# Splitting weights one buffer ahead, reading the gates first, and two output-projection tiles in two passes over chunks

## The chip, the cores and the metric

The kernel runs on one core of a Trainium2 chip. The metric is the device time of one execution in microseconds, and the time of a kernel is the median of its runs.

## The reference, cut to what matters

The program is four transformer layers on a sequence of 256 tokens with 1,024 features, batch 1, in float32. Each layer is a mixer followed by a gated feed-forward block (FFN), each with a norm in front, a norm behind and a residual sum. The first two layers also modulate their norms by a vector `c`.

```python
# layer 0: mixer_ab = compressed + selected + windowed attention (gated), and windowed attention with sinks
# layer 1: mixer_cd = block attention, and stick-breaking attention (no softmax)
y = jnp.concatenate([o_1, o_2], axis=-1) @ w_out          # every mixer ends in an output projection
x = x + gate * rms_norm(y, w)
# layers 2, 3: hybrid_mixer = dilated attention (with rope) and gated linear attention:
z = g_low @ gla_w_gate_up + gla_b_gate                    # the "gates": 16 columns of the input projection
log_alpha = jax.nn.log_sigmoid(z) / GLA_TAU
mixed = jnp.concatenate([a_out, g_out], axis=-1); m = mixed @ w_out
# FFN of every layer: (silu(h @ w_gate) * (h @ w_up)) @ w_down, inner width 2816
```

## The kernel before, in words

Activations lie transposed (features on partitions, 256 tokens along the free axis), in 8 chunks of 128 features. Every large product is made in three passes: weights and activations are each split into a high part (`wh`, `HH`) and the remainder (`wl`, `HL`), and `mm3` (L597 to L599) issues high x high, high x low and low x high into one PSUM bank.

The weights are read in a fixed list of tiles of up to 128 x 2048 numbers. SyncE loads tile i into `raw[i % 4]`. ScalarE makes the high part (`split_high`, L1165) and VectorE the remainder (`split_low`, L1611). Both write one of three buffers (`SPL = 3`), so tile k is split only when TensorE is done with tile k - 3. Each engine runs one written-out order; `next_tile` marks the start of a tile on an engine and splits up to two tiles ahead of it (`AHEAD = 3`), at that place in the engine's order. A tile of two 128-column blocks is 48 matmuls of 256 columns.

`s` counts the eight half layers: even ones are mixers (0 AB, 2 CD, 4 and 6 hybrids), odd ones FFNs. Generators keep the order: `weave` takes one step of a main generator (attention, stick-breaking, decays) and then one item of a filler (projections); `drain` runs the rest of one. `filled(f, 2)` goes on with single dummy matmuls (`spare`) once the filler is empty. On VectorE, `with_side` adds half a dot product of the modulation (L1641) after each step.

- `residual` (VectorE) ends a half layer: per chunk it scales Y, adds it to X and makes the low part of the next half layer's input. After chunk 6 it splits the third tile of the next half layer; at the end it splits the fourth. `scaled_h` is ScalarE's part. TensorE runs the first two tiles of the next half layer chunk by chunk with it.
- `ffn`: for each of 22 tiles VectorE reads two PSUM banks (gate, up), ScalarE takes the SiLU, VectorE multiplies, ScalarE and VectorE make high and low parts of the product.
- `hybrid`: the five gated-linear inputs (GQ 2, GK 2, GL 1: the gates) are read in the order GQ, GK, GL, then the rope tables are scaled (`COS`, `SIN`). `decays` starts with a matmul on GL and goes through some 30 short instructions on VectorE and ScalarE; `fill1` gives TensorE projections meanwhile, at the steps in `DECAY_FILL`.
- `transposed` turns the attention outputs O into chunks of `HH` and `HL`: TensorE transposes, ScalarE copies, VectorE subtracts. `o_ready` says which attention results a chunk needs. Then `out_proj` runs four tiles one after the other, the first one chunk by chunk.

Of the kernel before, what the change touches and what calls it, by code (L numbers as in the profile page):

```python
# [12 lines left out]
ALU = mybir.AluOpType  # L13
# [4 lines left out]
KC = 8  # L18
# [7 lines left out]
AHEAD = 3  # L26
# [180 lines left out]
STICK_OUT = (0, 2, 1, 3)  # L207

# [31 lines left out]
def build(nc, wall, xin, vecs, consts, onehot, sinks, table, gup, crow, out, scratch):  # L240
# [3 lines left out]
    with ctx:  # L244
# [336 lines left out]

        def exp_ln_tables(e):
            e.add_instruction(mybir.InstLoadActFuncSet(
                name=e.bass.get_next_instruction_name(), ins=[], outs=[], act_func_set_id=EXP_LN_SET))

        def tensor(e):
# [134 lines left out]
            def out_proj(s, m, ks=range(KC)):  # L721
                for t in range(4):
                    k, h, l = split_tile("T")
                    b = t % 4
                    claim(b)
                    q.wait_ge(s_lo, k + 1)
                    two = (b, 5 if t == 3 else b)
                    claim(two[1])
                    parts = [(128, 1024 * c, banks[two[c]][:, 256 * c:256 * c + 256]) for c in range(2)]
                    if t == 0:  # L730
                        blocks2_first(parts, h, l, lambda kc: (s_ol, 8 * m + list(ks).index(kc) + 1), ks)
                    else:
                        blocks2(parts, h, l)
# [134 lines left out]
            def mixer_ab(s):  # L868
# [65 lines left out]
                def fill():  # L934
                    yield from proj_T(0, AB_T[AB_PRE:AB_Q], AB_PRE, (2, 3))
                    yield from proj_M(0, AB_M[1:], 1, (3,))
                    gates()
                    yield
                    yield from compress()
                    yield from proj_T(0, AB_T[AB_Q:], AB_Q, (2, 3))  # L940
                    yield from compressed()

                f = fill()
                weave(attend(ab_steps(), 0), filled(f, 2))
                drain(f)
                drain(transposed(0))
                out_proj(s, 0)

            def mixer_cd(s):
# [50 lines left out]
                def fill():  # L1000
                    yield from proj_T(1, CD_T[CD_Q:CD_Q + 2], CD_Q, (2,))
                    yield from proj_M(1, CD_M[1:2], 1, (2,))
                    yield from proj_T(1, CD_T[CD_Q + 2:], CD_Q + 2, (2,))
                    yield from proj_M(1, CD_M[2:], 2, (2,))

                f = fill()
                weave(stick(), filled(f, 2))
                drain(f)
                drain(transposed(1, range(4), (4, 5, 6, 2)))
                out_proj(s, 1, (0, 1, 2, 3) + tuple(4 + c for c in STICK_OUT))  # L1010

            def hybrid(s, layer):
                m = 2 + layer
                two = []
                for b in range(2):
                    k, h, l = split_tile("T")
                    claim(b)
                    q.wait_ge(s_lo, k + 1)
                    rel[b] = [(s_tq, GLA_T * layer + 2 * b + 2)]
                    two.append((banks[b], h, l))  # L1020
# [18 lines left out]
                rel[2].append((s_tq, GLA_T * layer + GLA_T))  # L1039

                def decays():
                    for p in range(2):
                        claim(1)
                        q.wait_ge(s_tq, GLA_T * layer + GLA_T)
# [69 lines left out]
                f = fill1()  # L1114
                weave(decays(), now_and_then(f, DECAY_FILL))
# [5 lines left out]
                drain(transposed(m, range(4), n0=4))  # L1121
                out_proj(s, m, (4, 5, 6, 7, 0, 1, 2, 3))
# [26 lines left out]
        def scalar(e):  # L1149
# [99 lines left out]
            def out_proj(s):  # L1249
                for t in range(4):  # L1250
                    k = next_tile()
                    for m in (2 * t, 2 * t + 1):
                        if m < KC - 1:
                            q.wait_ge(s_y, 8 * s + m + 1)
                            square(2 * s + 1, m, Y[:, m, :])
                        else:
                            q.wait_ge(s_grp, GRP_END[k])
                            square(2 * s + 1, m, banks[5][:, 256:512])

            def ffn(s):  # L1260
# [6 lines left out]
                for j in range(FC):  # L1267
                    next_tile()
# [56 lines left out]
            def mixer_ab():  # L1325
# [45 lines left out]
                def fill():  # L1371
# [6 lines left out]
                    yield from compressed()  # L1378

# [6 lines left out]
                weave(attend(ab_steps(), 0, after), f)  # L1386
                drain(f)
                drain(transposed(0))
                out_proj(0)

            def mixer_cd(s):
# [43 lines left out]
                def fill():  # L1435
                    yield from proj_T(CD_T[CD_Q:CD_Q + 2], CD_Q, take, (2,))
                    yield from proj_M(CD_M[1:2], 1, take_m, (2,))
                    yield from proj_T(CD_T[CD_Q + 2:], CD_Q + 2, take, (2,))
                    yield from proj_M(CD_M[2:], 2, take_m, (2,))

# [3 lines left out]
                drain(transposed(1, range(4), (4, 5, 6, 2)))  # L1444
# [7 lines left out]
            def hybrid(s, layer):  # L1452
# [17 lines left out]
                q.wait_ge(s_grp, GRP_END[k])  # L1470
                take(5, banks[2][:, 256:512]).then_inc(s_take, 1)
# [85 lines left out]
                f = fill1()  # L1557
                weave(decays(), now_and_then(f, DECAY_FILL))
# [5 lines left out]
                drain(transposed(m, range(4), n0=4, scale_of=out_norm))  # L1564
# [35 lines left out]
        def vector(e):  # L1600
# [141 lines left out]
            def residual(s):  # L1742
# [21 lines left out]
                if scaled:  # L1764
                    added(0, own.n)
                    for c in range(1, KC):
# [47 lines left out]
            def out_proj(s):  # L1814
                for t in range(3):
                    k = next_tile()
                    q.wait_ge(s_grp, GRP_END[k])
                    for c in range(2):
                        e.tensor_copy(Y[:, 2 * t + c, :], banks[t][:, 256 * c:256 * c + 256]).then_inc(s_y, 1)
                    for c in range(2):  # L1820
                        add_square(s, 2 * t + c)
                k = next_tile()
                q.wait_ge(s_grp, GRP_END[k] - 1)
                e.tensor_copy(Y[:, 6, :], banks[3][:, 0:256]).then_inc(s_y, 1)
# [3 lines left out]
                e.tensor_copy(Y[:, 7, :], banks[5][:, 256:512]).then_inc(s_y, 1)  # L1828

            def ffn(s):  # L1830
# [8 lines left out]
                for j in range(FC):  # L1839
# [10 lines left out]
                    tt(v[:, 0:n], up[:, 0:n], RSX[:, 0:n], ALU.mult).then_inc(s_us, 1)  # L1850
                    next_tile()
# [6 lines left out]
                    background()  # L1858
# [74 lines left out]
            def mixer_ab(s):  # L1933
# [111 lines left out]
                def fill():  # L2045
# [6 lines left out]
                    yield from compressed()  # L2052

# [32 lines left out]
                weave(attend(ab_steps(), 0, after), with_side(f))  # L2086
                at.hold = False
                drain(f)
                drain(transposed(0))
                out_proj(s)  # L2090

            def mixer_cd(s):
# [35 lines left out]
                def fill():  # L2128
# [3 lines left out]
                    yield from proj_M(CD_M[2:])  # L2132

# [3 lines left out]
                drain(transposed(1, range(4), (4, 5, 6, 2)))  # L2137
# [3 lines left out]
                out_proj(s)  # L2141

            def hybrid(s, layer):
# [6 lines left out]
                for n in range(GLA_T):  # L2150
                    o, dst = banks[n // 2][:, 256 * (n % 2):256 * (n % 2) + 256], (hy.GQ, hy.GK)[n // 2 % 2][:, n % 2, :]
                    q.wait_ge(s_grp, GRP_END[k0[n // 2]])
# [4 lines left out]
                    else:  # L2157
                        q.wait_ge(s_take, TAKEN[m, "T", 5])
                        t = tt(hy.GL[:, :], o[0:16, :], RS[0:16, :], ALU.mult)
                    t.then_inc(s_tq, 1)  # L2160
                tt(hy.COS, cosT, RS[:, :], ALU.mult).then_inc(s_dve, 1)
                tt(hy.SIN, sinT, RS[:, :], ALU.mult).then_inc(s_dve, 1)
                own.up()
                own.up()
# [105 lines left out]
                def fill1():  # L2270
# [4 lines left out]
                    yield next(first)  # L2275
                    after_own()
# [21 lines left out]
                f = fill1()  # L2298
                weave(decays(), now_and_then(f, DECAY_FILL))
# [5 lines left out]
                drain(transposed(m, range(4), n0=4, scale_of=out_norm))  # L2305
                out_proj(s)
# [223 lines left out]
```

## Time and profile before

| | |
|---|---|
| median of 3 runs | 1466.99 us (1464.31 to 1469.38) |
| profiled execution: its own time, its span | 1467.17 us, 1465.4 us |
| TensorE busy | 1339.6 us (91%) |
| VectorE busy | 975.2 us (67%) |
| ScalarE busy | 653.1 us (45%) |
| mean granted TensorE clock | 0.961 |

"Busy" is the share of the span in which an engine executes; matmuls overlap, so TensorE's busy time holds no single price of a matmul. The clock is given as a share of 2.4 GHz: 1.00 is that level and 0.50 is 1.2 GHz.

### The profile page before, as it was taken

To read this page: it belongs to the slowest core of one execution; us is meant where nothing else is said; L and a number is where in the kernel's file an instruction comes from. 1 tells how busy PE (TensorE), PEld (TensorE's weight loads), DVE (VectorE), ACT (ScalarE), POOL (GpSimd) and SP (SyncE) were. 2 spreads that over 40 slices of the span, in tenths; PEclk is the share of its full clock that TensorE was granted. 3 is DMA by queue.
4 is the path that set the end of the run, shared out by engine and by line. 5 is a ranking of instruction groups with operands and counts; after the bars stand their busy time and mean duration, and the time that the engine had idled before them with its cause. 6 is when DMAs were issued, how large, how long until landed. Compare 5 with 4: busy or idle time off the path is not lost.

```text
span 1465.4 us, 24840 instructions
## 1 busy us (share of the span) xinstructions
PE 1339.6 (91%) x10456; PEld 1278.9 (87%) x10456; DVE 975.2 (67%) x1648; ACT 653.1 (45%) x1016; POOL 23.1 (2%) x48
## 2 busy tenths in 40 slices
PE   2899799999989998999998889999998898999996
PEld 1788598999988887999998779899997897899996
DVE  5567968886576678666567476766557655776654
ACT  1444345444444445445344454544434354444442
POOL 0000000000000000000000000000000000000000
PEclk9878799999999999999999999999999999999998
DMA  9836436767546552544543322444453232345451
GB/s 381 310 130 259 173 115 242 272 250 253 205 152 237 201 201 90 198 173 148 198 173 133 128 89 116 144 194 163 172 208 145 103 117 93 129 177 182 148 197 50
DMA packets 41195, 258.24 MB, mean 176 GB/s; under 512 B 4587, under 2 KB 6795, under 8 KB 16508
## 3 DMA queue, kind: packets, MB, share of 16 engines
q1 hardware_dynamic: 34320, 211.53, 38.9%
q0 software_dynamic: 5856, 42.21, 7.9%
q10 hardware_dynamic: 908, 2.91, 0.5%
q8 instruction: 83, 1.36, 0.3%
q14 instruction: 28, 0.23, 0.0%
HBM read 255.29 MB, written 1.08 MB: 175 GB/s over the span
## 4 chain that ended last, share of the span: by engine, by line
PE 66%; DVE 16%; ACT 11%; issue 5%; DMA 2%; SPq 0%; DVEq 0%; ACTq 0%
PE bank L597 20%; PE bank L599 19%; PE bank L598 19%; DVE t L1611 8%; PE bank L602 6%; ACT t L1165 4%; DVE t L1614 3%; DVE t L1641 3%; DMA t<-wall 2%; ACT t L1174 2%; ACT t L1312 1%; DVE t L1904 1%; PE bank L848 1%; PE bank L818 1%; DVE t L1919 1%
## 5 line engine op out<-in xcount | busy, mean ns | idle before, releaser
L597 PE MATMUL bank<-t 128*128 128x256 f32 (+3 forms) x2864 | 823.4, 287 | 20.5 <-DVE t L1611 10.6
L599 PE MATMUL bank<-t 128*128 128x256 f32 (+3 forms) x2864 | 814.7, 284 | 0.0
L598 PE MATMUL bank<-t 128*128 128x256 f32 (+3 forms) x2864 | 814.0, 284 | 0.0
L1611 DVE TENSOR_TENSOR t<-t 128x256 f32<-128x256 f32 (+9 forms) x589 | 588.2, 1012 | 228.2 <-ACT t L1165 163.0
L597 PEld LDWEIGHTS bank<-t 128*128 128x128 f32 x2864 | 547.4, 191 | 29.2 <-issue 24.6
L598 PEld LDWEIGHTS bank<-t 128*128 128x128 f32 x2864 | 548.5, 192 | 0.8
L599 PEld LDWEIGHTS bank<-t 128*128 128x128 f32 x2864 | 547.9, 191 | 0.3
L1165 ACT ACTIVATE t<-t 128x2048 fp32r<-128x2048 f32 (+3 forms) x213 | 364.4, 1712 | 51.1 <-PE bank L599 46.2
L602 PE MATMUL bank<-t 128*128 128x256 f32 (+8 forms) x1658 | 267.4, 325 | 77.1 <-DMA t<-consts 24.8
L602 PEld LDWEIGHTS bank<-t 128*128 128x128 f32 (+2 forms) x1658 | 210.9, 194 | 112.3 <-DMA t<-consts 24.8
L1174 ACT ACTIVATE t<-t 128x256 fp32r<-128x256 f32 (+1 forms) x138 | 61.6, 446 | 289.2 <-DVE t L1611 168.6
L1611 DVE TENSOR_TENSOR t<-bank,t 128x256 f32<-128x256 f32 (+7 forms) x240 | 103.1, 440 | 101.5 <-PE bank L599 92.1
L1641 DVE CUSTOM_DVE_ANT_0 t<-t 128x1024 f32<-128x1024 f32 x96 | 116.0, 1219 | 22.0 <-DMA t<-wall 11.6
L1614 DVE SCALAR_TENSOR_TENSOR t<-t 128x256 f32<-128x256 f32 (+3 forms) x216 | 99.5, 474 | 33.3 <-ACT t L1174 13.5
L1183 ACT ACTIVATE t<-t 128x256 f32<-128x256 f32 x72 | 29.0, 418 | 166.5 <-DVE t L1870 70.4
L1312 ACT ACTIVATE t<-t 128x128 f32<-128x128 f32 (+1 forms) x96 | 42.9, 448 | 75.2 <-DVE t L1904 73.5
L1174 ACT ACTIVATE t<-bank 128x256 f32<-128x256 f32 (+3 forms) x100 | 33.2, 364 | 55.0 <-PE bank L599 26.2
L1904 DVE CUSTOM_DVE_ANT_0 t<-bank,t 128x128 f32<-128x128 f32 (+1 forms) x96 | 31.3, 363 | 21.8 <-PE bank L602 21.8
L848 PE MATMUL bank<-t 128*128 128x128 f32 x144 | 29.3, 318 | 5.2 <-DVE t L1919 3.6
L1870 DVE COPY t<-bank 128x256 f32<-128x256 f32 x32 | 13.6, 424 | 30.7 <-PE bank L599 22.0
L848 PEld LDWEIGHTS bank<-t 128*128 128x128 f32 x144 | 17.0, 155 | 18.0 <-DVE t L1919 6.0
L1174 ACT ACTIVATE t<-bank,t 128x256 f32<-128x256 f32 (+1 forms) x40 | 17.2, 468 | 27.3 <-PE bank L599 23.2
(85 smaller groups left out, 286.9 us busy)
## 6 DMA issues: line engine op xcount, KB each, us to landing
t<-wall SPq DMA_DIRECT2D x150, 1024.0 KB, 4.8
t<-wall SPq DMA_DIRECT2D x64, 704.0 KB, 3.9
t<-wall POOLq DMA_DIRECT2D x40, 1024.0 KB, 6.0
t<-wall SPq DMA_DIRECT2D x6, 512.0 KB, 3.6
t<-scratch SPq DMA_DIRECT2D x1, 2048.0 KB, 9.8
t<-wall SPq DMA_DIRECT2D x2, 576.0 KB, 3.6
t<-xin ACTq DMA_DIRECT2D x1, 1024.0 KB, 9.8
out<-t SPq DMA_DIRECT2D x1, 1024.0 KB, 3.9
```

The costliest lines, as they stand in the source:

```text
L597: e.matmul(out, lh, rh, start=first, stop=False, skip_group_check=True)
L598: e.matmul(out, lh, rl, start=False, stop=False, skip_group_check=True)
L599: return e.matmul(out, ll, rh, start=False, stop=last, skip_group_check=True)
L602: return e.matmul(out, l, r, start=start, stop=stop, skip_group_check=True)
L848: t = e.transpose(banks[6][:, 128 * k:128 * k + 128], P.p[j % 3][:, 128 * k:128 * k + 128], ident)
L1165: e.activation(wh[k % SPL][:, 0:n], raw[i % RAW][:, 0:n], ACT.Copy).then_inc(s_hi, 1)
L1174: return e.activation(dst, src, ACT.Copy, **how)
L1312: e.activation(P.p[i % 3][:, h * a.K:h * a.K + a.K], P.s[i % 2][:, h * a.K:h * a.K + a.K], ACT.Exp, scale=-1.0, bias=nm, accum_out=a.sum[h ...
L1611: return e.tensor_tensor(out, a, b, op)
L1614: return e.scalar_tensor_tensor(out=out, in0=a, scalar=scalar, in1=b, op0=op0, op1=op1)
L1641: t = e.tensor_tensor_reduce(out=w, in0=w, in1=CB[:, :], scale=1.0, scalar=0.0, op0=ALU.mult, op1=ALU.add, accum_out=MODP[:, 2 * n + c:2 * ...
L1904: e.tensor_tensor_reduce(out=P.s[i % 2][:, hs], in0=banks[score_bank(m, i, h)][:, 0:a.K], in1=a.bias[h], scale=-1.0, scalar=a.start[h], op ...
```

## The change

Five things move; no arithmetic of the result is added or left out.

1. Splits a buffer ahead: in an FFN both engines split tile j + 3 (for j = 0 also j + 4) when tile j is done, before SiLU and product; in `residual` the third tile's split comes after all eight sums, and a hybrid's fifth tile is split there too. The side product moves ahead of the split.
2. Gates read first: a hybrid's VectorE reads GL first, then GK, GQ; `COS` and `SIN` are made later, inside the filler. TensorE, ScalarE and VectorE take one filler item before the decays start.
3. `out_first`: the first two output tiles are run together, chunk by chunk, in two passes: four chunks early, four when the other half of the attention is ready. In a hybrid the first pass stands between the attention and the last transposes; in AB and CD the transposes of chunks 0 to 3 and the first pass become items of the filler.
4. In AB the filler gives two items per step from step 18 on (`quicker`), and the dummy matmuls of AB and of the stick-breaking part are gone.
5. VectorE reads all four results of the two tiles, then splits the fourth tile, then sums squares; ScalarE splits it ahead of its squares.

```diff
+            def out_first(s, m, ks):
+                two = []
+                for t in range(2):
+                    k, h, l = split_tile("T")
+                    b = OUT_BANK[m][t]
+                    claim(b)
+                    q.wait_ge(s_lo, k + 1)
+                    rel[b] = [(s_y, 8 * s + 2 * t + 2)]
+                    two.append((b, h, l))
+                for n, kc in enumerate(ks):
+                    q.wait_ge(s_ol, 8 * m + n + 1)
+                    for b, h, l in two:
+                        for c in range(2):
...
+                            t = mm3(banks[b][:, 256 * c:256 * c + 256], h[:, a], l[:, a], HH[:, kc, :], HL[:, kc, :],
+                                    n == 0 and c == 0, n == KC - 1)
+                    yield
@@ AB, all engines @@
+                    yield from transposed(0, range(4), (2, 3))
+                    for _ in range(4):
+                        next(early)
+                        yield
-                weave(attend(ab_steps(), 0), filled(f, 2))
+                weave(attend(ab_steps(), 0), quicker(f, 18))
-                drain(transposed(0))
+                drain(transposed(0, range(4, 8), (4, 5, 6, 7), 4), early)
@@ CD @@
+                    yield from quicker(transposed(1, range(4), (7, 2)), 0, 2)
+                    for _ in range(4):
+                        next(early)
+                        yield
-                weave(stick(), filled(f, 2))
+                weave(stick(), f)
@@ hybrid @@
                 f = fill1()
+                next(f)
                 weave(decays(), now_and_then(f, DECAY_FILL))
...
-                drain(transposed(m, range(4), n0=4))
-                out_proj(s, m, (4, 5, 6, 7, 0, 1, 2, 3))
+                early = out_first(s, m, (4, 5, 6, 7, 0, 1, 2, 3))
+                for _ in range(4):
+                    next(early)
+                drain(transposed(m, range(4), (4, 5, 6, 1), 4), early)
+                out_proj(s, m)
@@ ScalarE: scaled_h, ffn @@
-                split_high(at.tile + AHEAD)
+                split_high(at.tile + AHEAD + (s % 2 == 0))
                 for j in range(FC):
+                    split_high(at.tile + AHEAD + (j == 0))
                     next_tile()
@@ VectorE: residual, ffn, hybrid @@
-                        if c == KC - 2:
-                            split_low(at.tile + AHEAD - 1)
+                    split_low(at.tile + AHEAD - 1)
                     low(KC - 1)
                     add_x_squares(n)
-                    split_low(at.tile + AHEAD)
+                    split_low(at.tile + AHEAD + (n % 2 == 0))
...
+                    background()
+                    split_low(at.tile + AHEAD + (j == 0))
                     next_tile()
...
-                    background()
...
-                for n in range(GLA_T):
+                for i, n in enumerate((4, 2, 3, 0, 1)):
```

## Rows read from the trace of the kernel before

**Rows 1.** Busy time by stretch: start:end, length, PE, PEld, DVE, ACT, POOL (count), clock, DMA

```profile
148.30:175.20 26.90, 21.40 (x108) 14.83 (x108) 25.40 (x87) 8.14 (x32) 2.65 (x5) 0.77 0.54 194
...
224.40:239.00 14.60, 12.31 (x100) 12.01 (x99) 13.36 (x21) 8.18 (x11) 0.53 (x1) 1.00 0.42 159
...
776.40:786.90 10.50, 6.37 (x28) 5.58 (x26) 8.88 (x14) 3.23 (x5) 0.00 (x0) 0.69 0.59 229
...
875.10:881.30 6.20, 1.96 (x11) 1.64 (x9) 2.58 (x6) 3.29 (x12) 0.00 (x0) 0.57 0.00 0
881.30:905.00 23.70, 23.70 (x194) 23.52 (x192) 15.23 (x20) 10.30 (x12) 0.00 (x0) 0.97 0.35 133
...
962.00:1036.00 74.00, 74.00 (x625) 74.00 (x624) 48.27 (x66) 32.33 (x39) 0.00 (x0) 1.00 0.47 168
...
1230.00:1255.00 25.00, 25.00 (x194) 24.82 (x192) 15.27 (x20) 10.35 (x13) 0.00 (x0) 0.91 0.32 126
```

**Rows 2.** Groups by line and shape, FFN stretch 962 to 1036 us

```profile
L1611 DVE TENSOR_TENSOR t<-t 128x2048 fp32r<-128x2048 f32 x13 | 29.7, 2281 | 0.0
L1165 ACT ACTIVATE t<-t 128x2048 fp32r<-128x2048 f32 x12 | 22.8, 1900 | 0.0
L1611 DVE TENSOR_TENSOR t<-bank,t 128x256 f32<-128x256 f32 x26 | 11.0, 422 | 19.4 <-PE bank L599 19.4
L1611 DVE TENSOR_TENSOR t<-t 128x256 fp32r<-128x256 f32 x13 | 5.5, 426 | 6.3 <-ACT t L1174 6.3
```

**Rows 3.** TensorE's timeline, fifth tile of each FFN: start, length, [idle before]

```profile
238.56 0.36 PE L597 MATMUL bank<-t 128*128 128x258 f32 x1 [2.29 <-DVE t L1611]
...
584.61 0.36 PE L597 MATMUL bank<-t 128*128 128x258 f32 x1 [2.27 <-DVE t L1611]
...
937.33 0.36 PE L597 MATMUL bank<-t 128*128 128x256 f32 x1 [1.50 <-DVE t L1611]
...
1287.33 0.35 PE L597 MATMUL bank<-t 128*128 128x256 f32 x1 [1.50 <-DVE t L1611]
```

**Rows 4.** VectorE's timeline, first `residual` into its FFN

```profile
218.18 2.62 DVE L1611 TENSOR_TENSOR t<-t 128x256 f32<-128x256 f32 x2
...
222.50 0.49 DVE L1614 SCALAR_TENSOR_TENSOR t<-t 128x256 fp32r<-128x256 f32 x1 [0.58 <-ACT t L1174]
...
236.12 2.29 DVE L1611 TENSOR_TENSOR t<-t 128x2048 fp32r<-128x2048 f32 x1
```

**Rows 5.** TensorE's timeline at the end of the two hybrid mixers: last transposes

```profile
879.69 1.94 PE L818 MATMUL bank<-t 128*128 128x128 f32 x8 [4.24 <-DVE t L2296]
...
1228.42 1.94 PE L818 MATMUL bank<-t 128*128 128x128 f32 x8 [4.23 <-DVE t L2296]
```

**Rows 6.** TensorE's timeline, first hybrid: gate matmul, and first matmul after the decays

```profile
780.71 1.19 PE L602 MATMUL bank<-t 16*128 16x256 f32 x2 [4.13 <-DVE t L1611]
...
817.72 0.39 PE L597 MATMUL bank<-t 128*128 128x256 f32 x1 [0.33 <-DVE t L1611]
```

**Rows 7.** VectorE's timeline, first hybrid: fifth tile's split, first decay step, first masked copy

```profile
776.67 2.29 DVE L1611 TENSOR_TENSOR t<-t 128x2048 fp32r<-128x2048 f32 x1 [1.55 <-ACT t L1165]
...
781.93 0.48 DVE L2179 TENSOR_SCALAR t<-bank,t 128x256 f32<-128x256 f32 x1 [0.38 <-PE bank L602]
...
815.64 0.50 DVE L2229 COPY_PREDICATED t<-t,bank 128x128 f32<-128x128 uint32 x2 [0.46 <-ACT t L1174]
```

**Rows 8.** TensorE's timeline, end of AB: the sixteen transposes

```profile
177.93 3.65 PE L818 MATMUL bank<-t 128*128 128x128 f32 x16 [3.18 <-DVE t L1611]
```

**Rows 9.** VectorE's timeline, end of AB: the last sum of the attention

```profile
177.09 0.69 DVE L1611 TENSOR_TENSOR t<-t 128x512 f32<-128x512 f32 x1
```

**Rows 10.** TensorE's timeline, CD: first matmul of the output projection

```profile
528.12 0.35 PE L597 MATMUL bank<-t 128*128 128x256 f32 x1 [1.65 <-DVE t L1611]
```

**Rows 11.** ScalarE's timeline, CD: an exponential of the stick-breaking part

```profile
519.54 0.51 ACT L1423 ACTIVATE t<-t 128x384 f32<-128x384 f32 x1
```

**Rows 12.** VectorE's timeline, CD: the stick-breaking step that follows it

```profile
519.95 0.55 DVE L1614 SCALAR_TENSOR_TENSOR t<-t 128x384 f32<-128x384 f32 x1
```

More of the change, by code:

```diff
@@ L580, in weave_before, with quicker @@
                 going = next(main, 0) is None
+        def quicker(gen, after, by=2):
+            for n in itertools.count():
+                for _ in range(by if n >= after else 1):
+                    if next(gen, gen) is gen:
+                        return
+                yield
         def exp_ln_tables(e):
@@ L1249, in out_proj @@
             def out_proj(s):
-                for t in range(4):
+                next_tile()
+                next_tile()
+                for m in range(4):
+                    q.wait_ge(s_y, 8 * s + m + 1)
+                    square(2 * s + 1, m, Y[:, m, :])
+                for t in (2, 3):
                     k = next_tile()
@@ L1378, in fill @@
                     yield from compressed()
+                    yield from transposed(0, range(4), (2, 3))
+                    for _ in range(4):
+                        yield
                 def after(a):
@@ L1385, in mixer_ab @@
                 f = fill()
-                weave(attend(ab_steps(), 0, after), f)
+                weave(attend(ab_steps(), 0, after), quicker(f, 18))
                 drain(f)
-                drain(transposed(0))
+                drain(transposed(0, range(4, 8), (4, 5, 6, 7), 4))
                 out_proj(0)
@@ L1439, in fill @@
                     yield from proj_M(CD_M[2:], 2, take_m, (2,))
+                    yield from quicker(transposed(1, range(4), (7, 2)), 0, 2)
+                    for _ in range(4):
+                        yield
                 f = fill()
@@ L1557, in hybrid @@
                 f = fill1()
+                next(f)
                 weave(decays(), now_and_then(f, DECAY_FILL))
@@ L1563, in hybrid @@
                 drain(f, g)
-                drain(transposed(m, range(4), n0=4, scale_of=out_norm))
+                drain(transposed(m, range(4), (4, 5, 6, 1), 4, out_norm))
                 out_proj(s)
@@ L1812, in proj_M, with out_proj, read @@
                     yield
[L1814 to L1821, printed above, removed]
+            def out_proj(s, m):
+                def read(c, b):
+                    o = banks[b][:, 256 * (c % 2):256 * (c % 2) + 256]
+                    e.tensor_copy(Y[:, c, :], o).then_inc(s_y, 1)
+                next_tile()
+                q.wait_ge(s_grp, GRP_END[SPLIT[at.tile]])
+                for c in range(4):
+                    read(c, OUT_BANK[m][c // 2])
+                next_tile()
+                for c in range(4):
+                    add_square(s, c)
+                k = next_tile()
+                q.wait_ge(s_grp, GRP_END[k])
+                for c in (4, 5):
+                    read(c, OUT_BANK[m][2])
+                for c in (4, 5):
+                    add_square(s, c)
                 k = next_tile()
                 q.wait_ge(s_grp, GRP_END[k] - 1)
-                e.tensor_copy(Y[:, 6, :], banks[3][:, 0:256]).then_inc(s_y, 1)
+                read(6, OUT_BANK[m][3])
                 add_square(s, 6)
@@ L2052, in fill @@
                     yield from compressed()
+                    yield from transposed(0, range(4), (2, 3))
+                    for _ in range(4):
+                        yield
                 def after(a, g):
@@ L2132, in fill @@
                     yield from proj_M(CD_M[2:])
+                    yield from quicker(transposed(1, range(4), (7, 2)), 0, 2)
+                    for _ in range(4):
+                        yield
                 f = fill()
@@ L2275, in fill1 @@
                     yield next(first)
+                    tt(hy.COS, cosT, RS[:, :], ALU.mult).then_inc(s_dve, 1)
+                    tt(hy.SIN, sinT, RS[:, :], ALU.mult).then_inc(s_dve, 1)
+                    own.up()
+                    own.up()
                     after_own()
```

59 lines of the change are left out of this document (28 added, 31 removed).

## The prediction

> **What bounds the kernel now.** I read the busy time by stretch first. Inside an FFN TensorE runs without a gap at the upper clock: 625 matmuls in 74.0 us, 0.118 us each [rows 1]. So 24 matmuls cost 2.84 us, a tile of 48 costs 5.68 us and the 192 of an output projection 22.7 us. Nothing in the change shortens that; it can only fill TensorE's pauses. At the end of AB's attention VectorE is busy 25.4 of 26.9 us and sets the end, and where TensorE has paused for some 4 us the clock row falls to 0.57 or 0.69, between the two levels [rows 1]. Then I read TensorE's timeline for each pause that the change aims at, and VectorE's and ScalarE's beside it for what stands in front of the releasing instruction. The reader is to see who is last before each pause, and what that engine does just before.
>
> The sum is made against the profiled execution (1467.2 us, span 1465.4 and 1.8 around it), which stands 0.2 us above the median of the runs.
>
> **FFN entries (four).** Every FFN stalls at its fifth tile: 2.29, 2.27, 1.50 and 1.50 us, each time for VectorE [rows 3]. In the first, the releaser is the tile's own split, which runs from 236.12 to 238.41 [rows 4]: it was queued behind two tiles' worth of reads, products and side products. With the change ScalarE makes the fifth tile's high part (1.90 us) right after the norm, and VectorE its low part (2.28 us [rows 2]) behind the first reads and a side product, about 5 us earlier. What is late next is the sixth tile's split. I walk VectorE's queue: two reads 0.7, side product 1.2, split 2.2, product 0.4, a 0.6 wait for ScalarE's copy (before, the side product covered it), subtraction 0.35 make 5.45 us per tile against TensorE's 5.68. The sixth split ends 0.4 us ahead of its use and the lead grows by 0.2 us a tile, so all four stalls go: 7.6 us.
>
> Also, the third tile's split stands among the last chunks: of the two instructions that begin at 218.18 and take 2.62 us one is this split, and the last low part comes at 222.50 [rows 4]. Moved behind the eighth sum, the split covers ScalarE's part of chunk 7. The low part of chunk 7 comes 0.6 us earlier, and 8 of TensorE's last 12 matmuls are then already done, another 0.5 us. That is 1.1 us at four entries, 4.4 us. Entries together: 12.0 us.
>
> **Hybrid ends (two).** TensorE waits 4.24 and 4.23 us for the attention norm, then transposes 8 times, then runs 192 matmuls [rows 5]. Chunks 4 to 7 are ready before that wait, so the first pass (4 chunks x 12 matmuls, 5.7 us) fills it and overruns by 1.4 us. Behind it come the transposes (1 us) and 1.3 us until ScalarE and VectorE have chunk 0, no longer hidden under chunks 4 to 7. Today, from the start of the pause, the first takes 6.2 us up to the projection and 23.5 of the next stretch's 23.7, at a clock of 0.97 [rows 1]: 29.7 us. After: 5.7 + 1.0 + 0.3 + 5.7 + 11.4 = 24.1, the 0.3 being what of the copies the later transposes do not cover. I add back 0.2 for the hand-over: 5.4 us gained. In the second hybrid the projection takes 25.0 us at 0.91 [rows 1], because its restart at the lower level lasts longer; that pause is gone, so 6.6 us. Together 12.0 us. The four reads (4 x 0.42) and the fourth tile's split (1.9 + 2.3) take 5.9 us one after the other, but ScalarE's part runs during the reads: about 4.3 us, under the third tile's 5.68. Without that cover it would cost 0.5 us.
>
> **Hybrid starts (two).** TensorE idles 4.13 us before the gate matmul at 780.71, which waits for GL, fifth in VectorE's order and behind the fifth tile's split of 776.67 [rows 6, 7]. Now 24 projection matmuls stand there, at the upper clock, and GL is read first. But the fifth tile's split moves ahead of the norm on ScalarE (norm 0.4 us later), and the extra filler item puts the sixth tile's split between the reads and the first decay step on VectorE: I get that step at 782.65 against 781.93 [rows 7], 0.7 us later. Behind it the queue is shorter by that split and longer by `COS`, `SIN` (0.7 us) and a rope. Walking on, the first half of the decays ends 3.1 us earlier, but the second half no earlier, and the masked copy of 815.64 [rows 7] comes at about the same time. What TensorE waits for at 817.72 is the rope of the tile in bank 2 [rows 6]: it now precedes the masked copies instead of following them and ends near 813.6, 4.1 us earlier. With one weight matmul group after that instead of before, 3.0 us remain, plus 0.5 from the moved third split: 3.5 us each, 7.0 together. This walk crosses three engines in some 40 steps; bounds 0 and 6 us each, the latter from the 4.13 us pause plus the half-clock loss (24 matmuls in about 5.1 us, in a stretch at 0.69 [rows 1]).
>
> **AB's end.** Today VectorE writes the last sum at 177.09 + 0.69 [rows 9]; then TensorE makes sixteen transposes (3.65 us [rows 8]) and 192 matmuls. After it, only eight transposes with their copies (1.8 us), one pass (5.7) and two tiles (11.4) are left: 18.9 against 3.65 + 22.7, saving 7.5 us. Against that VectorE, the bound here, gets four subtractions (4 x 0.42 [rows 2]) ahead of its last attention write, and with two items a step three hand-overs stand bare that other work hid, some 0.35 us each by VectorE's waits for ScalarE here. So 7.5 - 1.7 - 1.0 = 4.8 us. Bounds 0 and 8 us: no row shows two filler items in one step.
>
> **CD's end.** Today, from the last stick-breaking values: transposes 1.0, a wait of 1.65 [rows 10], 22.7, which makes 25.4 us. After: three of four early chunks 4.3, four chunks 5.7, tiles 11.4, together 21.4, so 4.0 saved. But the first two transposed chunks are queued on ScalarE behind the exponential of 519.54 [rows 11], and VectorE's two subtractions behind those copies: ready at 520.5, done at 521.2, then the side product, 522.4. Only then comes the step that ran at 519.95 [rows 12], 2.4 us late; the second pair adds 0.2. Net 1.4 us. If the order absorbs the delay it is 4.0; if the clock falls there, minus 3.
>
> Sum: 12.0 + 12.0 + 7.0 + 4.8 + 1.4 = 37.2, so 1467.2 - 37.2 = **1430 us**.
>
> **A page against the rows.** A pause of 2.29 us leaves the clock at 1.00, one of 4.24 us drops it to a mean of 0.57 around it [rows 1, 3, 5]. The change deletes dummy matmuls in AB and CD. On this the Trainium skill ("TensorE: Matmul & The Clock Gate", section "What's actually happening") says that the throttled state is the default and activity releases it. By that rule the early chunks in AB and CD could run at 1.2 GHz, and the sum would be 1437 as in the second rival.
>
> **The rivals.**
> (a) Only pauses with a named releaser are won. The attention ends of AB and CD and the decays are chains over VectorE and ScalarE; added waits eat what TensorE does early. For it: VectorE at 25.4 of 26.9 us, and my CD walk. Then 12.0 + 12.0 remain: 1443 us.
> (b) The early chunks of AB and CD run at the lower level. In AB 48 matmuls at twice 0.118 take 5.7 us longer; in CD, where half of the first pass lies in a wait, I take 1.5: 1437 us. Against it: TensorE is busier there than before, apart from the 3 us around the delayed step.
> (c) More is won: CD keeps 4.0, hybrid starts give 6 each, AB 8: 12 + 12 + 12 + 8 + 4 = 48, so 1419 us.
> (d) Slower: splitting tile j + 3 only when tile j is done ties the FFN's loop to TensorE. From the end of tile j: 1.9 + 2.3 + product 0.4 + copy 0.6 + subtraction 0.4 + reads 0.8 = 6.4 us against 5.68. Were this loop closed, 88 tiles x 0.7 = 63 us would be lost, and the kernel would end at 1430 + 63 = 1493 us; it turns slower from a loop of 5.68 + 37/88 = 6.1 us. Against it: tile j + 3 is used two tiles later, ScalarE's split waits for TensorE and its own last copy only, and VectorE still idles 19.4 + 6.3 of 74 us in an FFN [rows 2].
> (e) The split ahead does nothing: the sixth tile's split takes the stall over. The 7.6 us fall away: 1437 us.
>
> **How the numbers follow.** The forecast (1424 to 1436) gets 0.45, (a) 0.18, (b) and (e), which end together, 0.17, (c) 0.13, (d) 0.07. The range has to leave out no more than 0.2. It reaches from 1415 (all upper bounds, with 1 us more per hybrid end) to 1447 (case (a) with AB and CD losing 4 us by the clock), and leaves out (d) and the tails of (a) and (c). About 0.3%, 4.4 us, is what a measurement of this kernel can tell from no change: all cases but (d) end far below 1462, and a mixture of (d) with the rest could end near the old time, so faster 0.91, same 0.03, slower 0.06.
>
> **What would show it.** Right: no idle time over 0.5 us at the fifth tile of any FFN; TensorE busy from the last attention values of a hybrid into the transposes, and two projections without a stretch at 0.50; 24 matmuls ahead of the gate matmul; AB's last attention write 2 to 4 us later, its last output matmul 3 to 7 us earlier; in CD VectorE's wait on ScalarE before the step of [rows 12]. Wrong: an idle TensorE between tiles inside an FFN (d), at the sixth tile (e), a clock of 0.50 over the first passes (b), or the end of the decays at the old distance from the first split of the hybrid (a).

## The result, and the profile after

The changed kernel takes **1451.66 us** (median of 4 runs, 1449.74 to 1455.71) against 1466.07 for the kernel before beside it (4 runs): a ratio of 0.9903, 95% interval 0.9875 to 0.9931. It gained 14.4 us where 37 were forecast, and lies above the range. The profiled execution has a span of 1454.0 us (before 1465.4); it took 1455.71 us, the longest of the four, so its stretches below add up to 11 us of gain and not to 14.

In the changed kernel the three products of a split matmul stand at L606 to L608, single matmuls at L611, the output transposes at L843, VectorE's subtractions and sums at L1662 and its reads of the output projection at L1867, ScalarE's splits at L1203 and squares at L1221.

First the busy time by stretch (columns as in [rows 1]): AB's last attention steps, the 9.2 us behind the first output projection, an FFN, the first hybrid's end in two stretches, the second hybrid's end.

```profile
149.00:178.00 29.00, 21.94 (x94) 15.02 (x93) 21.91 (x77) 8.26 (x32) 1.59 (x3) 0.65 0.42 145
206.40:215.60 9.20, 5.13 (x14) 3.97 (x13) 5.43 (x13) 2.78 (x7) 0.00 (x0) 0.63 0.50 197
974.00:1048.00 74.00, 74.00 (x626) 74.00 (x624) 45.83 (x61) 33.89 (x41) 0.00 (x0) 1.00 0.46 161
870.10:881.80 11.70, 9.76 (x58) 9.22 (x56) 2.69 (x7) 3.40 (x12) 0.00 (x0) 0.71 0.01 1
881.80:898.90 17.10, 17.08 (x143) 17.09 (x144) 12.04 (x17) 9.21 (x12) 0.00 (x0) 1.00 0.40 137
1215.80:1242.00 26.20, 24.25 (x201) 23.70 (x200) 14.73 (x23) 12.61 (x23) 0.00 (x0) 1.00 0.26 89
```

The FFN is full, as in [rows 1]. At AB's end it is no longer VectorE that is full (21.91 of 29 us), and the clock is at 0.65. Then TensorE's timeline, in order: the gate matmul of the first hybrid, the first pass of its output projection and the transposes behind it, and the first matmul of each mixer's sum of squares.

```profile
777.20 0.69 PE L611 MATMUL bank<-t 16*128 16x256 f32 x2
...
871.96 0.55 PE L606 MATMUL bank<-t 128*128 128x256 f32 x1 [1.52 <-issue]
880.35 1.04 PE L843 MATMUL bank<-t 128*128 128x128 f32 x8
...
210.61 5.75 PE L611 MATMUL bank<-t 128*128 128x256 f32 x14 [4.07 <-DVE t L1662]
...
555.36 5.06 PE L611 MATMUL bank<-t 128*128 128x256 f32 x11 [4.06 <-DVE t L1662]
903.27 3.35 PE L611 MATMUL bank<-t 128*128 128x256 f32 x7 [4.08 <-DVE t L1662]
1246.38 3.90 PE L611 MATMUL bank<-t 128*128 128x256 f32 x9 [4.08 <-DVE t L1662]
```

The pauses of [rows 5, 6] in front of the transposes and of the gate matmul are gone: nothing stands before the gate matmul, and before the first pass there is only a new, shorter pause. But behind every output projection there is a pause that no step of the prediction had: TensorE has finished the projection and waits 4.07 us for VectorE to finish the sum of squares (from the start of the last matmul to that of the first sum: 1.25 us before, 4.35 now).

The same two profiles cut at the same TensorE instructions, and five of the experiments below beside them (us, differences of start times in TensorE's timeline; "pauses" from the last projection matmul to the first sum, four of them; "FFNs" from that sum to the last FFN matmul, in the first FFN to a matmul of CD's projections 32.5 us behind it, in every column; "CD" from there to its last projection matmul; "hybrid starts" from the last FFN matmul to the last attention values, "hybrid ends" from these to the last projection matmul):

| stretch | before | changed | split last | first bank | chain single | all three | split ahead only |
|---|---|---|---|---|---|---|---|
| AB from 115 us | 89.76 | 91.28 | 91.48 | 90.06 | 85.57 | 85.11 | 89.92 |
| pauses (4) | 5.00 | 17.40 | 0.48 | 17.43 | 17.42 | 0.48 | 5.00 |
| FFNs (4) | 825.45 | 814.99 | 816.97 | 815.08 | 813.42 | 816.91 | 811.29 |
| CD | 113.44 | 111.60 | 111.31 | 111.58 | 111.73 | 114.33 | 114.26 |
| hybrid starts (2) | 243.33 | 235.93 | 235.46 | 235.02 | 235.86 | 235.35 | 239.73 |
| hybrid ends (2) | 60.60 | 55.11 | 52.52 | 49.02 | 52.53 | 49.02 | 59.37 |
| sum | 1337.58 | 1326.31 | 1308.22 | 1318.19 | 1316.53 | 1301.20 | 1319.57 |

Changed against before: FFNs 10.5 gained, hybrid starts 7.4, hybrid ends 5.5, CD 1.8; AB 1.5 lost and the pauses 12.4 lost. Together 11.3, and 0.1 in the stretches outside.

Two of these rows hold an accident of this one execution. AB has the same code in the changed kernel and in the first, second, third and sixth experiment, and takes 88.8 to 91.5 us there (before and in the last run 89.8 and 89.9): no gain is shown, and no loss. The hybrid ends have the same code in the changed kernel and in the first, second, fourth and fifth experiment, and take 52.5 or 52.6 us in those four; the 2.6 us more in the changed kernel's trace are a single pass at the lower level (see below).

### The profile page after: what moved, and what is told of

It is laid out like the page before. It is cut to its first block, busy times and chain, and to the rows that moved or that the text cites. A ratio compares the mean times of both kernels' runs of the same rounds, so it can differ in the third digit from the quotient of the medians.

```text
span 1454.0 us, 24828 instructions
## 1 busy us (share of the span) xinstructions
PE 1338.0 (92%) x10448; PEld 1278.9 (88%) x10448; DVE 974.9 (67%) x1648; ACT 656.9 (45%) x1016; POOL 23.1 (2%) x48
## 4 chain that ended last, share of the span: by engine, by line
PE 69%; DVE 15%; ACT 9%; issue 5%; DMA 2%; DVEq 0%; ACTq 0%
PE bank L606 20%; PE bank L608 20%; PE bank L607 20%; PE bank L611 9%; DVE t L1662 7%; ACT t L1203 4%; DVE t L1665 3%; DVE t L1692 2%; ACT t L1212 2%; DMA t<-wall 1%; PE bank L873 1%; ACT t L1356 1%; DVE t L1867 1%; DVE t L1965 1%; DMA t<-crow 1%
## 5 line engine op out<-in xcount | busy, mean ns | idle before, releaser
L606 PE MATMUL bank<-t 128*128 128x256 f32 (+3 forms) x2864 | 821.2, 287 | 26.6 <-DVE t L1662 12.6
L608 PE MATMUL bank<-t 128*128 128x256 f32 (+3 forms) x2864 | 812.3, 284 | 0.0
L1662 DVE TENSOR_TENSOR t<-t 128x256 f32<-128x256 f32 (+10 forms) x589 | 588.5, 1013 | 288.5 <-ACT t L1203 224.3
L606 PEld LDWEIGHTS bank<-t 128*128 128x128 f32 x2864 | 545.0, 190 | 35.2 <-issue 17.9
L608 PEld LDWEIGHTS bank<-t 128*128 128x128 f32 x2864 | 545.2, 190 | 0.3
L1203 ACT ACTIVATE t<-t 128x2048 fp32r<-128x2048 f32 (+3 forms) x213 | 365.5, 1717 | 106.1 <-PE bank L608 97.6
L611 PE MATMUL bank<-t 128*128 128x256 f32 (+9 forms) x1650 | 273.0, 333 | 71.1 <-DMA t<-consts 24.5
L611 PEld LDWEIGHTS bank<-t 128*128 128x128 f32 (+3 forms) x1650 | 219.1, 201 | 105.3 <-DMA t<-consts 24.5
L1662 DVE TENSOR_TENSOR t<-bank,t 128x256 f32<-128x256 f32 (+6 forms) x240 | 97.3, 437 | 24.2 <-PE bank L611 10.4
L1221 ACT ACTIVATE t<-t 128x256 f32<-128x256 f32 x72 | 28.7, 415 | 142.3 <-DVE t L1931 70.1
```

What stands on the lines that cost most here:

```text
L606: e.matmul(out, lh, rh, start=first, stop=False, skip_group_check=True)
L608: return e.matmul(out, ll, rh, start=False, stop=last, skip_group_check=True)
L611: return e.matmul(out, l, r, start=start, stop=stop, skip_group_check=True)
L1203: e.activation(wh[k % SPL][:, 0:n], raw[i % RAW][:, 0:n], ACT.Copy).then_inc(s_hi, 1)
L1662: return e.tensor_tensor(out, a, b, op)
```

## The experiments

The first four are the changed kernel with a small edit each, the second with the first one's as well; the kernel before beside them took 1464.52 us (11 runs). The diffs show the main lines.

**Who makes the new pause.** VectorE's timeline of the changed kernel, from the reads of the first two tiles to the last sum in front of 210.61:

```profile
195.16 1.42 DVE L1867 COPY t<-bank 128x256 f32<-128x256 f32 x4 [1.59 <-PE bank L608]
196.49 2.62 DVE L1662 TENSOR_TENSOR t<-t 128x2048 fp32r<-128x2048 f32 x2
199.66 0.96 DVE L1662 TENSOR_TENSOR t<-t 128x256 f32<-128x256 f32 x2 [0.55 <-ACT t L1221]
201.77 2.29 DVE L1662 TENSOR_TENSOR t<-t 128x2048 fp32r<-128x2048 f32 x1 [1.16 <-ACT t L1203]
203.98 0.75 DVE L1867 COPY t<-bank 128x256 f32<-128x256 f32 x2
204.88 0.95 DVE L1662 TENSOR_TENSOR t<-t 128x256 f32<-128x256 f32 x2 [0.15 <-ACT t L1221]
207.02 2.29 DVE L1662 TENSOR_TENSOR t<-t 128x2048 fp32r<-128x2048 f32 x1 [1.18 <-ACT t L1203]
209.23 0.42 DVE L1867 COPY t<-bank 128x256 f32<-128x256 f32 x1
210.13 0.43 DVE L1662 TENSOR_TENSOR t<-t 128x256 f32<-128x256 f32 x1 [0.48 <-ACT t L1221]
```

The four reads end near 196.5. Behind them stand the fourth tile's split, three sums of squares with a wait for ScalarE's squares, and the split of the first FFN tile with a wait for ScalarE's half: only then, at 203.98, are the third tile's two reads taken. From there on VectorE is a tile behind; the seventh chunk is read at 209.23 and not, as before, in time with TensorE. The first experiment takes the third tile's reads ahead of the FFN tile's split:

```diff
-                k = next_tile()
-                q.wait_ge(s_grp, GRP_END[k])
+                q.wait_ge(s_grp, GRP_END[SPLIT[at.tile]])
                 for c in (4, 5):
                     read(c, OUT_BANK[m][2])
+                next_tile()
                 for c in (4, 5):
                     add_square(s, c)
```

> Only VectorE's order at the end of the output projection is changed: the third tile's two reads go ahead of the split of the next FFN tile. Theory (order): the 4.3 us in which TensorE stands before the sum of squares are VectorE's queue; the reads of the third tile come at 200.6 and not at 203.98 us, and the sixth square's sum about 2.1 us earlier, so each of four pauses shrinks to about 2.2 us: 4 x 2.1 = 8.4, 1443 us. Rival (buffers): two tiles held through two passes free their split buffers together, so the splits bunch and the last sum comes no earlier in whatever order: 1451 us, pauses still 4.3.

Measured: 1440.82 us (6 runs; ratio 0.9827, 0.9795 to 0.9859). VectorE and the first sum on TensorE:

```profile
199.43 0.76 DVE L1867 COPY t<-bank 128x256 f32<-128x256 f32 x2 [0.24 <-PE bank L608]
200.34 5.36 DVE L1662 TENSOR_TENSOR t<-t 128x2048 fp32r<-128x2048 f32 x4 [0.16 <-ACT t L1203]
205.62 0.42 DVE L1867 COPY t<-bank 128x256 f32<-128x256 f32 x1
206.52 0.43 DVE L1662 TENSOR_TENSOR t<-t 128x256 f32<-128x256 f32 x1 [0.48 <-ACT t L1221]
```

```profile
207.00 2.31 PE L611 MATMUL bank<-t 128*128 128x256 f32 x5 [1.91 <-DVE t L1662]
```

The reads now wait for TensorE (0.24) and not TensorE for them. The pause is 2.17 us from the last matmul at each of the four places, where 2.2 was worked out; the order is the cause, and the rival that the splits bunch in any order is out. The row of 5.36 us holds two sums and two splits in one block; the second split is what is left of the pause. The second experiment moves that one too:

```diff
-                k = next_tile()
+                k = SPLIT[at.tile]
                 q.wait_ge(s_grp, GRP_END[k] - 1)
                 read(6, OUT_BANK[m][3])
                 add_square(s, 6)
                 q.wait_ge(s_grp, GRP_END[k])
                 q.wait_ge(s_sq, SQ0[2 * s + 1] + 8)
                 read(7, 5)
+                next_tile()
```

> As the run before, and the second FFN tile's split moves behind the last read of the output projection. Order theory: the last sum follows TensorE's last matmul at once, pauses 0.1 to 1.3 us, while the split then delays the residual by about 0.6 us: 4 x 3.5 = 14, 1438 us, and the stretches at clock 0.50 behind the pauses shrink. Rival (buffers): the late split is missed by the FFN's second tile, whose chunks then wait for VectorE: 1448 to 1451 us.

Measured: 1438.52 us (6 runs; 0.9812, 0.9787 to 0.9836). TensorE, then VectorE:

```profile
206.34 0.28 PE L608 MATMUL bank<-t 128*128 128x256 f32 x1
206.45 2.85 PE L611 MATMUL bank<-t 128*128 128x256 f32 x11
```

```profile
204.92 0.42 DVE L1867 COPY t<-bank 128x256 f32<-128x256 f32 x1
205.82 0.43 DVE L1662 TENSOR_TENSOR t<-t 128x256 f32<-128x256 f32 x1 [0.48 <-ACT t L1221]
207.14 0.42 DVE L1867 COPY t<-bank 128x256 f32<-128x256 f32 x1 [0.89 <-ACT t L1221]
207.48 2.65 DVE L1662 TENSOR_TENSOR t<-t 128x2048 fp32r<-128x2048 f32 x4
210.16 0.17 DVE L1665 SCALAR_TENSOR_TENSOR t<-t 128x8 f32<-128x8 f32 x1
```

The sum follows the last matmul at once. The split is not free: the residual starts behind it at 210.16, TensorE then stands 2.25 us at 212.19 before the first FFN tile, and from the sum to the third tile it takes 18.9 us at the first FFN where the run before took 17.9. By this count VectorE has no more room here: 8 reads and 6 sums of about 0.4 us and three splits of 2.3 are some 12.5 us, in the 11.4 us from the end of the second pass to the last matmul.

**What stands before the hybrids' first pass.** At 871.96 and at 1217.67 TensorE starts the pass 1.9 us after the start of the last attention matmul, and 1.52 of them are idle. The first two tiles use banks 2 and 3, and the transposes of chunks 6 and 7 use them just before.

```diff
-OUT_BANK = ((2, 3, 0, 1), (2, 7, 0, 4), (2, 3, 0, 1), (2, 3, 0, 1))
+OUT_BANK = ((2, 3, 0, 1), (2, 7, 0, 4), (0, 2, 3, 1), (0, 2, 3, 1))
```

> Only the banks of the output projection in the two hybrids change: the first tile goes to bank 0, the second to bank 2, the third to bank 3. Theory: the 1.89 us before the first pass are the claim of bank 3, which the transposes of chunk 7 hold until VectorE has read it at 1217.57 us; with bank 3 not needed the pass starts some 1.5 us earlier in each hybrid: 3 us, 1448.7, and 2.6 more if the first hybrid's pass then runs at the upper clock. Rival (norm): the transposes behind the first pass wait for the attention norm (ready at 1220.24) and the copies anyway, the pause only moves: 1451 to 1452 us.

Measured: 1447.63 us (6 runs; 0.9869, 0.9844 to 0.9894), 4.0 below the changed kernel, by medians whose intervals overlap; what carries the reading is the traces. TensorE's timeline, first hybrid:

```profile
870.24 0.47 PE L606 MATMUL bank<-t 128*128 128x256 f32 x1
...
876.16 1.03 PE L843 MATMUL bank<-t 128*128 128x128 f32 x8
877.62 0.39 PE L606 MATMUL bank<-t 128*128 128x256 f32 x1 [0.43 <-DVE t L1665]
```

The pause is gone whole, the pass takes 5.8 us, and the norm is no new wait. Both ends take 24.5 us, 49.0 together against the 52.5 of four traces with the old banks: the bank is worth 3.5 us. The trace of the changed kernel had called this wait "issue"; the bank is shown by its going away: the idle 1.52 us stand at all ten ends of the five traces with the old banks, and at none of the six with the new. In the changed kernel's first hybrid the pass took 8.3 us (TensorE ran part of it at the lower level: 0.71 over 870.1:881.8), but that is one of ten; behind the other nine pauses it took 5.7.

**AB's doubled steps.** In AB the change takes two filler items a step from step 18 on, and with that puts a transpose of the compressed attention's probabilities and the product that needs their copy into one step. The fourth run doubles steps 9 to 17 instead:

```diff
-                weave(attend(ab_steps(), 0), quicker(f, 18))
+                weave(attend(ab_steps(), 0), quicker(f, 9, 2, 18))
```

> Only AB's doubled steps move: two filler items in attention steps 9 to 17 instead of 18 to 26; the same 36 items, one a step at the end. Theory (chain and clock): AB gains nothing in the changed kernel because each doubled step puts a waiting item right behind its producer; TensorE pauses 3.39 us at 153.2, drops to half clock for 20.5 us and VectorE then waits for it (1.79 + 1.59 + 2.56 us). Without that the last attention write comes some 4 us earlier: 1447 to 1448 us. Rival (VectorE bound): the four subtractions and the copies fill VectorE in any arrangement, and the doubled steps cost in the middle what they cost at the end: 1451 to 1452 us.

Measured: 1453.53 us (6 runs; 0.9913, 0.9888 to 0.9939): no measurable difference to the changed kernel, as the rival had it. But the timelines say why. The first fence is the changed kernel, the second this run; L948 is the transpose, the line behind it the product:

```profile
153.20 0.30 PE L948 MATMUL bank<-t 128*128 128x128 f32 x1 [1.22 <-ACT t L1409]
156.60 2.80 PE L611 MATMUL bank<-t 128*128 128x512 f32 x6 [3.10 <-DVE t L2094]
```

```profile
149.58 0.28 PE L948 MATMUL bank<-t 128*128 128x128 f32 x1
154.12 2.81 PE L611 MATMUL bank<-t 128*128 128x512 f32 x6 [4.26 <-DVE t L2094]
```

With steps 18 to 26 doubled the pair of the first query block falls into one step, with 9 to 17 that of the second; in each run the block whose pair shares a step has the pause. My run had moved the pair and not parted it. The next run parts both. It and the three after it stand beside a kernel before of 1466.44 us (9 runs). As in the run before, the edit shown for TensorE is made on ScalarE and VectorE too.

```diff
-                weave(attend(ab_steps(), 0), quicker(f, 18))
+                weave(attend(ab_steps(), 0), twice(f, (9, 10, 11, 12, 13, 23, 24, 25, 26)))
```

> The changed kernel with AB's nine doubled steps moved to steps 9 to 13 and 23 to 26, so that the ten items of the compressed attention go one a step, as in the kernel before. The run with doubled steps 9 to 17 kept one such pair (the transpose of the probabilities and the product that waits for their copy) in one step, and kept the pause: 4.26 us, and the half clock behind it. Theory (chain): without the pair the pause of 3 to 4 us goes, TensorE stays at the upper clock from 150 to 175 us, and AB's output projection ends 3 to 5 us earlier than in the changed kernel: 1447 us. Rival (VectorE bound): VectorE, with four more subtractions, sets the end of the attention in any arrangement; AB as long as before, 1450 to 1452 us.

Measured: 1445.56 us (4 runs; 0.9860, 0.9847 to 0.9873), 6.1 below the changed kernel; AB takes 85.57 us. What VectorE waited for in AB's last attention steps, first in the changed kernel (149 to 178 us), then here (145 to 174 us, its lines eight further down in the kernel); then busy time here:

```profile
DVE t L1965 <- PE bank L611: 3.4, 2, 1.8
DVE t L1662 <- PE bank L611: 2.6, 1, 2.6
DVE t L2080 <- ACT t L1409: 0.4, 1, 0.4
DVE t L1662 <- ACT t L1212: 0.2, 1, 0.2
```

```profile
DVE t L1670 <- ACT t L1220: 0.2, 1, 0.2
```

```profile
145.00:174.00 29.00, 21.21 (x126) 15.37 (x124) 28.09 (x95) 10.46 (x44) 2.11 (x4) 0.82 0.50 178
```

VectorE is full again (28.09 of 29 us) and waits for TensorE no more. The half of the theory that spoke of the clock came out in part: it is 0.82 here against 0.65, but not the upper level, and TensorE still pauses once, 2.75 us, for VectorE. So the 5.7 us by which AB is shorter (3.3 to 5.9 against the five traces of AB as changed) go with VectorE's waits for a TensorE that stood still and then ran slowly; how much of them the lower clock made is not told apart.

**Together, and one part alone.**

> Both mended orders together: VectorE's order at the end of the output projections (13.1 us by itself against the changed kernel) and bank 0 for the hybrids' first tile (4.0 by itself). If the two are separate waits they add up: 1434 to 1435 us. If part of either was the clock that the other gives back, less: 1437 us. No pause over 0.5 us before any sum of squares of a mixer, and none over 0.5 us before the hybrids' first pass.

Measured: 1434.14 us (5 runs; 0.9776, 0.9763 to 0.9789): the two add up.

> The run before with AB's compressed attention one item a step as well. Chain theory: another 3 to 5 us, 1430 to 1431 us, which is what was forecast for the change itself. VectorE-bound rival: no difference from the run before, 1434 to 1435 us.

Measured: **1430.05 us** (4 runs; 0.9751, 0.9738 to 0.9764), 2.5% below the kernel before and the fastest here. Its hybrid ends:

```profile
858.00:883.00 25.00, 24.55 (x203) 23.90 (x201) 15.50 (x25) 13.81 (x24) 0.00 (x0) 1.00 0.30 106
1195.50:1220.00 24.50, 24.07 (x202) 23.82 (x201) 15.49 (x25) 13.48 (x24) 0.00 (x0) 1.00 0.31 99
```

The last run is the kernel before with the first of the five points alone, the splits a buffer ahead. It was meant as the FFN part, but the line with `% 2` (VectorE has its like) acts at the two hybrids' entries too, where the fifth tile is then split ahead:

```diff
-                split_high(at.tile + AHEAD)
+                split_high(at.tile + AHEAD + (s % 2 == 0))
...
                 for j in range(FC):
+                    split_high(at.tile + AHEAD + (j == 0))
...
+                    background()
+                    split_low(at.tile + AHEAD + (j == 0))
                     next_tile()
```

> The kernel before with nothing but the FFN part of the change: the fifth tile's split before the loop, the later ones behind the reads, the third tile's behind the eighth sum. The forecast gave this part 12.0 us (7.6 stalls, 4.4 at the last chunks): 1453 to 1454 us. By the stretches of the two traces it is worth 10.5 (2.5, 4.4, 1.7, 1.8), of which 2.1 more than the stall in the second FFN may be the clock: 1455 to 1457 us. If the sixth tile's split took the stall over it would be 1462 or more.

Measured: 1448.41 us (4 runs; 0.9876, 0.9863 to 0.9890), 18.0 below before, better than both figures of the expectation: this part alone does as much as the whole change. Its FFNs gain 14.2 us and its hybrid starts 3.6 (table). In the changed kernel the FFNs gained only 10.5; there each begins behind a pause of 4.35 us, the first at a clock of 0.63 (206.4:215.6), and with the pause at 2.17 us the FFNs of the first experiment gained 13.4 (825.45 to 812.05).

## Why the prediction was wrong

Its terms, against the changed kernel and the run with all three mended (before minus after, from the table):

| term | forecast | changed | all three |
|---|---|---|---|
| FFNs (four entries) | 12.0 | 10.5 | 8.5 |
| hybrid ends | 12.0 | 5.5 (8.1 in four other traces) | 11.6 |
| hybrid starts | 7.0 | 7.4 | 8.0 |
| AB | 4.8 | -1.5 (-1.7 to 0.9 in five traces) | 4.7 |
| CD | 1.4 | 1.8 | -0.9 |
| sum of squares behind the projections | 0 | -12.4 | 4.5 |

That all three edits together end at the forecast's 1430 us is in part luck: the sum of squares gives 4.5 us that were not in the sum, and the FFNs and CD together give 5.8 less than was forecast for them.

**The step that failed** is a sentence at the end of the hybrid ends: the four reads and the fourth tile's split "take 5.9 us one after the other, but ScalarE's part runs during the reads: about 4.3 us, under the third tile's 5.68. Without that cover it would cost 0.5 us." It counted what the change added and not what already stood in that queue. Between the four reads and the third tile's reads VectorE has two splits, three sums and two waits for ScalarE, 7.5 us (196.49 to 203.98). With the four reads that makes 8.8 us (195.16 to 203.98) where 4.3 were counted, and it stands under a third tile of 5.68: 3.1 over. The price was not 0.5 us (its own 5.9 over 5.68 would be 0.2) but 3.1, and the helper is called by four mixers, not by two: 12.4 us. The first two experiments, which move nothing but these instructions, give 10.8 and 13.1 us back.

**Hybrid ends.** The mechanism was right: transposes without a wait, the first pass in the attention norm's shadow. I had the pass begin with the pause; the bank held by chunk 7 made it 1.9 us later in both hybrids, a term that the sum had not. That is 3.5 of the missing 6.5 us; 2.6 are the one pass at the lower level. Without the bank an end is 24.5 us where 24.1 plus 0.2 was worked out.

**AB.** The 1.0 us that I gave to three bare hand-overs was the mis-sized term: one hand-over alone stopped TensorE for 3.10 us, and VectorE, which I had taken as the bound, then waited 6.0 us for TensorE. AB's last attention write came 8.4 us later, not 2 to 4. With the pair parted AB gains 4.2 us (4.7 in the run with all three) against a forecast of 4.8.

**What was right.** The stalls at the fifth tile are gone, all four; VectorE's timeline of the changed kernel has that split at 230.68, long before the tile, and the third tile's split at 225.05, in one row with the last sum and ahead of the last low part:

```profile
225.05 2.62 DVE L1662 TENSOR_TENSOR t<-t 128x256 f32<-128x256 f32 x2
227.59 0.48 DVE L1665 SCALAR_TENSOR_TENSOR t<-t 128x256 fp32r<-128x256 f32 x1
...
230.68 2.29 DVE L1662 TENSOR_TENSOR t<-t 128x2048 fp32r<-128x2048 f32 x1 [0.29 <-ACT t L1203]
```

The part was worth more than 12 us when nothing stood before it (14.2). Of that, 7.6 are the stalls; without them each fifth tile starts 1.1 us earlier behind the first sum, as was forecast for the low parts. The second FFN gained 2.7 us more than the third and fourth, 0.8 of it by its longer stall, and it is the one that had run at 0.86 over 580:592 us before. In CD VectorE's wait for ScalarE is at 522.13, before the step of [rows 12], for 1.7 to 2.1 us gained in the four changed traces whose mean clock over CD is that of the kernel before, 0.97.

**Hybrid starts: the number, not the walk.** They gained 7.4 us for 7.0, with 24 more matmuls in front of the gate matmul. But 3.6 of the 7.4 come with the splits ahead alone (last run), to which the sum gave 1.0 (0.5 each for the third split). VectorE's rope and masked copy, and TensorE behind the rope, in the changed kernel's first hybrid:

```profile
809.81 0.42 DVE L1662 TENSOR_TENSOR t<-bank,t 128x256 f32<-128x256 f32 x1
812.37 0.50 DVE L2291 COPY_PREDICATED t<-t,bank 128x128 f32<-128x128 uint32 x2 [0.46 <-ACT t L1212]
810.28 0.58 PE L606 MATMUL bank<-t 128*128 128x256 f32 x1 [4.65 <-DVE t L1662]
```

Counted from the first sum behind the FFN (754.08 us before, 752.87 now), the rope ends 6.2 us earlier where 4.1 were walked, the masked copy comes 2.1 earlier where none was, and the first decay step 0.3 earlier where it was to be 0.7 later. TensorE stands for the rope longer than before, 4.65 us here and 6.25 in the second hybrid. That these errors nearly cancel is luck.

**The rivals.** (a) named the right kind, added waits that eat what TensorE does early, and ended nearest (1443); but it placed them in AB, CD and the decays; of these only AB bears it out, and the hybrid starts were won in full. (b): the early chunks ran at the upper level (0.93 over AB's first 48 matmuls, 1.00 over CD's first 12); what ran low in AB was the attention ahead of them (0.65). The rule weighed there (the Trainium skill, "TensorE: Matmul & The Clock Gate", "What's actually happening") agrees with the rows at another place: the pauses of 4.07 us were followed by low clocks. Whether the deleted dummy matmuls had a part in AB's 0.65 no run separates; with the pair parted and still without them it is 0.82, and 0.77 before. The row read beside that rule, 224.40:239.00, ends just behind its pause: the clock stays at 1.00 behind the first FFN's pause of 2.29 us (238.5:250), but behind the second FFN's of 2.27 it is 0.68 (584.6:590). (d) and (e): TensorE is busy 74.00 of 74.00 us in the FFN shown, and no FFN has an idle time at the sixth tile. The range missed because it held no case of a new wait in a part that I took for covered; its lower end, by its own terms, is 1417 and not 1415, which changes nothing here.

## What to carry to other kernels

Where reads are moved together or ahead, write down every instruction of the reading engine between them and the next tile's reads, old ones too, with its waits on other engines, and set the sum against that tile's time; then multiply by the callers of the helper. An early pass needs its banks as well as its data: look who read them last. Where two items of a woven filler go into one step, see that none of the pairs is a producer and its consumer over another engine.

## What the runs showed of the hardware

The four pauses of 4.07 us were each followed by a lower clock: 0.63, 0.63, 0.64 and 0.81 on the mean of the next 9.2 us from the last matmul. With the same pauses at 1.9 us it was 0.81 behind the first and 1.00 behind the other three. Shorter pauses did not act the same way each time: behind an idle time of 1.52 us the hybrids' first pass ran 5.7 us in nine of ten cases and 8.3 in one, and of two pauses of 2.3 us in the kernel before one was followed by 1.00 and one by 0.68. CD, whose instructions hardly differ among the changed kernels, took 110.9 to 114.6 us: the mean clock over it is 0.93 in the two longest (114.3 and 114.6) and 0.97 in four of 111.3 to 111.7. What lowered it there was not followed.
